# Decoder trunk on eight cores: gMLP norm split over three engines, x loaded in quarters, and work moved between stages

## The edit

The normalisation of `v` in gMLP was three operations of VectorE on one buffer; now ScalarE scales and shifts by rstd and -mean*rstd, VectorE multiplies by the gain and GpSimd adds the bias, over four buffers (three of them the tiles `sq`). Two buffers take turns for most of the mixed results. Eight instead of six of the `gl` tokens stand ahead of the last `u`, and `wsb` is made before them. At the start, x arrives in four loads per tile instead of one, ScalarE makes the first rotary table after the first norm's statistics instead of before it, the first projection waits for h chunk by chunk, and GpSimd issues five of its first eight weight loads later. In the attention part the taps of conv half 0, tile 0, stand ahead of the projections of (a, 1), the diagonals are made in eight portions of four at other places, and the query masks in two halves. In the dense part the residual addition of w_out's tile 3 goes from w_up's first four steps, two chunks each, to every second step of w_up, one chunk each, all on GpSimd; VectorE's share of the other tiles comes one step later; the h of tile 1 is made under w_down of tile 0 instead of under w_up, those of tiles 2 and 3 some steps later than before under the same w_down; and SyncE issues each store of x three steps later.

```diff
@@ -283,7 +283,7 @@
         prod = tile_(mix, "prod", 64)
-        tile_(mix, "gap1", 16)
+        nmr = tile_(mix, "nmr", 16)
@@ -349,7 +349,7 @@
         ld_c, ld_f, ld_p, ld_pos, ld_ind, ld_g, ld_pw = [sig(n) for n in ("ld_c", "ld_f", "ld_p", "ld_pos", "ld_ind", "ld_g", "ld_pw")]
-        ld_xst = [sig("ld_xst%d" % i) for i in range(2)]
+        ld_xst = [[sig("ld_xst%d_%d" % (i, c)) for c in range(4)] for i in range(2)]
         ld_x = [sig("ld_x%d" % i) for i in range(NT)]
@@ -413,6 +423,8 @@
         ROT_LAG = 2
+        STORE_LAG = 3
+        GL_EARLY = 8
@@ -423,7 +435,7 @@
-            first = norm_x(0, ("xq", "xs", "xr", "xo")) + [("lam",)]
+            first = norm_x(0, ("xq", "xs", "xr")) + [("tab",)] + norm_x(0, ("xo",)) + [("lam",)]
             for t in range(NT):
@@ -439,18 +451,16 @@
                 if t == 3:
-                    first += [("gl", n) for n in range(6)]
+                    first += [("wsb",)] + [("gl", n) for n in range(GL_EARLY)]
                 first += [("u", t, 1)]
...
             mixes = [("mm", t, cc) for t in range(NT) for cc in range(2)]
-            norms = [("gl", n) for n in range(6, 16)]
+            norms = [("gl", n) for n in range(GL_EARLY, 16)]
             for n, tok in enumerate([("cga", cc, t) for cc in range(2) for t in range(NT)]):
                 first += [tok] + norms[2 * n:2 * n + 2]
-                if n == 1:
-                    first.append(("wsb",))
                 if n == 5:
@@ -466,8 +476,9 @@
             fill["a", 0] = proj_part("d", 0)
-            fill["d", 0] = proj_part("a", 1)
-            fill["d", 0] += [("dc", 0, t, i) for t in range(NT) for i in range(8)]
+            fill["d", 0] = [("dc", 0, 0, i) for i in range(8)] + proj_part("a", 1)
+            fill["d", 0] += [("dc", 0, t, i) for t in range(1, NT) for i in range(8)]
             fill["a", 1] = proj_part("d", 1)
@@ -497,11 +508,11 @@
                         if qt + 2 < NT:
-                            slots[i - 1].append(("qm", c, qt + 2))
+                            chain(i - 1, [("qm", c, qt + 2, half) for half in range(2)], (0, 1))
                     if g == "d" and hh == 0 and qt == 0:
-                        slots[i - 3].append(("qm", c, 1))
+                        chain(i - 4, [("qm", c, 1, half) for half in range(2)], (0, 1))
                     if g == "d" and hh == 0 and qt == 0:
-                        slots[ATT_AT[u + (0,)] - 3].append(("qm", c, 0))
+                        chain(ATT_AT[u + (0,)] - 9, [("qm", c, 0, half) for half in range(2)], (0, 3))
                     if g == "a" and c == 1:
@@ -533,11 +544,9 @@
                     i += 6
-                for cc in range(2):
-                    i = place_of("dc", cc, 0, 0)
-                    if cc > 0:
-                        i = max(i, place_of("dc", 0, NT - 1, 7) + 11)
-                    chain(i - 9, [("diag", cc, k) for k in range(4)], (0, 2, 2, 2))
+                for cc, g in enumerate("aa"):
+                    i = [i for i, st in enumerate(ATT) if st[:2] == (g, cc)][0]
+                    chain(i + 7, [("diag", cc, k) for k in range(8)], (0, 3, 3, 3, 3, 3, 3, 3))
                 return slots
@@ -675,8 +684,8 @@
-        def h_ready(l, t):
-            return nout.at(0, "x", t, 7) if l == 0 else hout.at(("n", l, t), 7)
+        def h_ready(l, t, c=7):
+            return nout.at(0, "x", t, c) if l == 0 else hout.at(("n", l, t), c)
@@ -740,10 +749,11 @@
                 place(YSTAT, n0 + c // 2 + 1, ("o", t, c))
-                place(RESID, n0 + 4 + c // 2, ("o", t, c))
+                place(RESID, n0 + 4 + c // 2 if t < NT - 1 else STEP_OF["U", 0, 1 + 2 * c], ("o", t, c))
             place(RSY, n0 + 4, ("o", t))
-        for t, q0, r0, h0, per in ((0, ("O", 1, 2), ("O", 2, 2), ("O", 2, 3), 2), (1, ("O", 2, 2), ("O", 3, 2), ("U", 0, 1), 1), (2, ("U", 0, 6), ("U", 0, 19), ("D", 0, 0), 2), (3, ("D", 0, 0), ("D", 0, 5), ("D", 0, 6), 2)):
+        for t, q0, r0, h0, per in ((0, ("O", 1, 2), ("O", 2, 2), ("O", 2, 3), 2), (1, ("O", 2, 2), ("O", 3, 2), ("D", 0, 0), 4), (2, ("U", 0, 6), ("D", 0, 2), ("D", 0, 3), 2), (3, ("D", 0, 2), ("D", 0, 7), ("D", 0, 7), 2)):
             for c in range(8):
@@ -822,8 +832,11 @@
                 e.wait_ge(*w_loaded(l, g, c, kind))
-                e.wait_ge(*h_ready(l, t))
+                if (g, c, kind) != ("a", 0, "k"):
+                    e.wait_ge(*h_ready(l, t))
             for kc in range(4 * part, 4 * part + 4):
+                if (g, c, kind) == ("a", 0, "k"):
+                    e.wait_ge(*h_ready(l, t, kc))
                 i = e.matmul(PS.of("proj", *key), lhsT=W(g, c, kind)[:, kc, :], rhs=hT[:, kc, sl(t)], start=kc == 0, stop=kc == 7)
@@ -938,7 +951,7 @@
                 n = t * 4 + s4
-                e.wait_ge(*vln.at(l, n))
+                e.wait_ge(*vadd.at(l, n))
                 for hh in range(2):
@@ -953,7 +966,7 @@
             bank = PS.of("dc", l, cc, t)
-            e.wait_ge(*dia.at(l, cc, part // 2))
+            e.wait_ge(*dia.at(l, cc, part))
             for k in range(4 * part, min(31, 4 * part + 4)):
@@ -1126,8 +1139,8 @@
             for c in range(8):
-                if c == 0:
-                    e.wait_ge(*ld_xst[t % 2].at(t))
+                if c % 2 == 0:
+                    e.wait_ge(*ld_xst[t % 2][c // 2].at(t))
                 if t > 0:
@@ -1193,6 +1206,9 @@
                 act_norm_rs(e, 0, "x", a[0])
+            if kind == "tab" and l == 0:
+                act_tables(e, 0)
+                e.wait_ge(*ld_p.at())
             if kind == "dtab" and l == 0:
@@ -1231,6 +1247,12 @@
                 e.activation(out=rsd[:, half], in_=rsd[:, half], func=AF.Exp, scale=-0.5).then_inc(*ln2.tick(l, "exp", *a))
+            if kind == "gl":
+                n = a[0]
+                e.wait_ge(*lnb.at(l, n // 8))
+                if n >= 4:
+                    e.wait_ge(*vadd.at(l, n - 4))
+                e.activation(out=VT[n % 4], in_=vgl[:, n, :], func=AF.Identity, scale=rsd[:, n:n + 1], bias=nmr[:, n:n + 1]).then_inc(*vnm.tick(l, n))
             if kind == "ns":
@@ -1270,7 +1292,7 @@
-            return xad_v.at(l, grp, t, c) if grp == "o" and c % 2 == 1 else xad_p.at(l, grp, t, c)
+            return xad_v.at(l, grp, t, c) if grp == "o" and t < NT - 1 and c % 2 == 1 else xad_p.at(l, grp, t, c)
@@ -1383,8 +1405,6 @@
         def scalar_program(e):
-            act_tables(e, 0)
-            e.wait_ge(*ld_p.at())
             for l in range(L):
@@ -1494,13 +1514,13 @@
-        def dve_qmask(e, l, c, qt):
+        def dve_qmask(e, l, c, qt, half):
             e.wait_ge(*qkr.at(l, "d", c, "q", qt, 0))
...
                 e.wait_ge(*score.at(l, *last_step(("d", c - 1, qt + 2, 1))))
-            for g in range(4):
+            for g in (2 * half, 2 * half + 1):
                 e.tensor_scalar(out=Qm[:, qt % 2, g, :], in0=Qd[:, qt, :], scalar1=GMASK[:, g:g + 1], scalar2=None, op0=ALU.mult).then_inc(*qms.tick(l, c, qt, g))
@@ -1537,25 +1557,24 @@
+        def dve_ln_bias(e, l, half):
+            h = slice(8 * half, 8 * half + 8)
+            e.wait_ge(*ln2.at(l, "exp", half))
+            e.scalar_tensor_tensor(out=nmr[:, h], in0=mv[:, h, 0], scalar=-1.0, in1=rsd[:, h], op0=ALU.mult, op1=ALU.mult).then_inc(*lnb.tick(l, half))
         def dve_vln(e, l, n):
...
                 e.wait_ge(*ld_g.at(l))
-            else:
-                e.wait_ge(*vln.at(l, n - 1))
-            if n % 8 == 0:
-                e.wait_ge(*ln2.at(l, "exp", n // 8))
-            e.tensor_scalar(out=vtmp, in0=vgl[:, n, :], scalar1=mv[:, n, 0:1], scalar2=rsd[:, n:n + 1], op0=ALU.subtract, op1=ALU.mult).then_inc(*vln.tick(l, n, 0))
-            e.wait_ge(*vln.at(l, n, 0))
-            e.tensor_tensor(out=vtmp, in0=vtmp, in1=glnb[:, 0, :], op=ALU.mult).then_inc(*vln.tick(l, n, 1))
-            e.wait_ge(*vln.at(l, n, 1))
-            e.tensor_tensor(out=vgl[:, n, :], in0=vtmp, in1=glnb[:, 1, :], op=ALU.add).then_inc(*vln.tick(l, n))
+            e.wait_ge(*vnm.at(l, n))
+            e.tensor_tensor(out=VT[n % 4], in0=VT[n % 4], in1=glnb[:, 0, :], op=ALU.mult).then_inc(*vln.tick(l, n))
...
                 x_gone(e, l, 1)
-            for k in range(8 * part, min(31, 8 * part + 8)):
+            for k in range(4 * part, min(31, 4 * part + 4)):
                 i = e.tensor_scalar(out=diag[:, k, :], in0=IDENT, scalar1=wdw[:, l, cc, k:k + 1], scalar2=0.5, op0=ALU.mult, op1=ALU.mult)
@@ -1585,6 +1604,8 @@
                 dve_bn(e, l, *a)
+            if kind == "rsd":
+                dve_ln_bias(e, l, *a)
             if kind == "gl":
@@ -1605,9 +1626,11 @@
                 e.wait_ge(*mmix.at(l, t, cc))
-                if (t, cc) != (0, 0):
-                    e.wait_ge(*mixm.at(l, *((t, 0) if cc else (t - 1, 1))))
-                e.tensor_tensor(out=stmp, in0=PS.of("mm", l, t, cc), in1=gb[:, cc, :], op=ALU.add).then_inc(*smx.tick(l, t, cc))
+                n = 2 * t + cc
+                n -= 2 if n <= 6 else 1
+                if n >= 0:
```

(50 more changed lines are left out.)

## The program it belongs to

```python
for i in range(DEPTH):
    h = rms_norm(x, pre_mix_norm[i])
    z_a, z_b, z_c, z_d = jnp.split(h @ w_in[i], [3 * GW, 5 * GW, 7 * GW], axis=-1)   # GW = 256
    out_a = rms_norm(merge_heads(moba_attention(rope(q_a), rope(k_a), v_a)), out_norm_a[i])
    u, v = jnp.split(jax.nn.gelu(z_b), 2, axis=-1)                     # gMLP
    v = layer_norm(v, gmlp_ln_g[i], gmlp_ln_b[i])
    s = jnp.einsum("hij,bnjhd->bnihd", tril(gmlp_ws[i]), v_in_chunks_of_128) + gmlp_bs[i]
    out_b = rms_norm(u * s, out_norm_b[i])
    a, g = jnp.split(z_c, 2, axis=-1)
    y = causal_dwconv(a * jax.nn.sigmoid(g), conv_dw_w[i], conv_dw_b[i])    # width 31
    out_c = rms_norm(silu(layer_norm(y, ...)) @ conv_pw_w[i] + conv_pw_b[i], out_norm_c[i])
    out_d = diff_attention(...)            # two softmax maps per head, 32 features each
    y = jnp.concatenate([out_a, out_b, out_c, out_d], axis=-1) @ w_out[i]
    x = x + rms_norm(y, post_mix_norm[i])
    u = causal_dwconv(rms_norm(x, pre_ffn_norm[i]) @ w_up[i], ffn_conv_w[i], ffn_conv_b[i])  # width 3
    g, val = jnp.split(u, 2, axis=-1)
    x = x + rms_norm((jax.nn.gelu(g) * val) @ w_down[i], post_ffn_norm[i])
    gate = jax.nn.sigmoid(rms_norm(x, pe_gate_norm[i]) @ w_pe_gate[i])
    x = x + gate * (p[i] @ w_pe_proj[i])
```

## Where the time went without the edit

| quantity | value |
|---|---|
| time, median of 3 runs | 2470.53 us (lowest 2469.31) |
| the profiled execution: time, span of the slowest core | 2465.37 us, 2463.8 us |
| granted TensorE clock, the eight cores | 0.967 to 0.975 |
| busy share of the span: PE, DVE, ACT, POOL | 88%, 58%, 57%, 37% |
| chain that ended last: PE, issue, DVE, ACT, POOL, DMA | 52%, 13%, 13%, 9%, 8%, 5% |
| 0 to 60 us (first norms and projections): PE, DVE, ACT busy | 25.10, 30.96, 29.16 us |
| 60 to 130 us (projections, gMLP): PE, DVE, ACT busy | 54.64, 45.45, 34.48 us; clock 0.90 |
| 240 to 300 us (attention d, projections of a 1): PE, DVE, ACT busy | 42.23, 42.49, 29.71 us; clock 0.86 |
| 1200 to 1240 us (gate steps of layer 0): PE busy, DMA share | 30.63 us, 0.87 |
| 2080 to 2380 us (w_up and w_down of layer 1): PE busy | 290.55 us |

### One profiled run, no edit

How to read it: one execution, slowest core, us unless ns; L and a number is a source line. 1 busy time by engine, 2 the same in 40 slices (tenths; PEclk the granted TensorE clock), 3 DMA queues, 4 the chain that set the end, 5 groups by cost and what they waited for, 6 DMA issues and landing times.

```text
span 2463.8 us, 40475 instructions; the slowest of 8 cores (2449.7 to 2463.8 us)
## 1 busy us (share of the span) xinstructions
PE 2160.5 (88%) x11344; PEld 1002.7 (41%) x11344; DVE 1426.1 (58%) x2189; ACT 1404.9 (57%) x2205; POOL 920.9 (37%) x939
## 2 busy tenths in 40 slices
PE   4777798888799999999888778988897999999998
PEld 2433444333344434444344334444343443444443
DVE  5654724654684846666576546255547758374746
ACT  4536577787464736454452556768864646273733
POOL 3332302244741715252513322032456326061613
PEclk9989999999899999999999899999998999999999
DMA  7424363622145454443633335245222644544425
GB/s 196 104 33 78 57 86 50 118 78 78 58 136 166 136 154 149 136 147 117 154 122 57 46 69 86 43 78 99 69 77 83 175 137 135 175 138 146 141 97 180
DMA packets 66945, 270.11 MB, mean 110 GB/s; under 512 B 8144, under 2 KB 9936, under 8 KB 62576
## 3 DMA queue, kind: packets, MB, share of 16 engines
q1 hardware_dynamic: 53728, 210.30, 26.4%
q0 software_dynamic: 13008, 57.22, 15.5%
HBM read 305.83 MB, written 57.67 MB: 148 GB/s over the span
## 4 chain that ended last, share of the span: by engine, by line
PE 52%; issue 13%; DVE 13%; ACT 9%; POOL 8%; DMA 5%; DVEq 0%; ACTq 0%; POOLq 0%; SPq 0%
PE psp L1079 12%; PE psp L1089 10%; PE psp L890 6%; PE psp L909 5%; POOL yt L1836 4%; PE psp L959 3%; PE psp L827 3%; POOL fT L1849 3%; PE psp L1068 3%; PE psp L849 2%; ACT P L1172 2%; DMA wgs<-wgt_s 2%; DVE tap L1677 2%; PE psp L1100 2%; PE psp L815 2%
## 5 line engine op out<-in xcount | busy, mean ns | idle before, releaser
L1079 PE MATMUL psp<-hT_sb,wups 128*128 128x512 bf16 x2816 | 638.9, 383 | 32.3 <-DVE tap L1679 26.5
L1172 ACT ACTIVATE P<-psp 128x1024 bf16<-128x1024 f32 x480 | 416.4, 891 | 195.9 <-PE psp L892 110.7
L1079 PEld LDWEIGHTS psp<-hT_sb,wups 128*128 128x128 bf16 x2816 | 272.1, 98 | 383.2 <-issue 76.5
L1089 PE MATMUL psp<-fT,wdns 128*128 128x512 bf16 x1408 | 314.9, 379 | 9.5 <-POOL fT L1849 6.4
L1677 DVE SCALAR_TENSOR_TENSOR tap<-psp,pv_sb,tap 128x511 f32<-128x511 f32 x352 | 262.4, 745 | 76.1 <-ACT tap L1378 65.0
L1378 ACT ACTIVATE tap<-psp,pv_sb 128x512 f32<-128x512 f32 x352 | 268.8, 774 | 36.8 <-PE psp L1079 34.2
L1679 DVE SCALAR_TENSOR_TENSOR tap<-psp,pv_sb,tap 128x510 f32<-128x510 f32 x352 | 263.3, 748 | 38.1 <-DVE tap L1677 1.8
L1849 POOL TENSOR_TENSOR fT<-tap 128x512 bf16<-128x512 f32 x176 | 226.2, 1287 | 88.5 <-ACT tap L1383 82.6
L1304 ACT ACTIVATE sq<-psp 128x512 bf16<-128x512 f32 x128 | 76.0, 596 | 295.1 <-PE psp L1089 255.9
L1669 DVE TENSOR_SCALAR yt<-psp,pv_sb 128x512 f32<-128x512 f32 x96 | 71.8, 748 | 265.6 <-ACT sq L1304 265.6
L1836 POOL TENSOR_TENSOR yt<-yt,rsY 128x512 f32<-128x512 f32 x128 | 171.5, 1346 | 132.6 <-ACT rsY L1309 132.6
(11 more groups left out here) (179 smaller groups left out, 3015.3 us busy)
## 6 DMA issues: line engine op xcount, KB each, us to landing
wups<-wup_s SPq DMA_DIRECT2D x176, 512.0 KB, 3.6
wdns<-wdn_s SPq DMA_DIRECT2D x64, 704.0 KB, 4.2
wup_s<-w_up POOLq DMA_DIRECT2D x44, 512.0 KB, 9.0
wgs<-wgt_s SPq DMA_DIRECT2D x32, 512.0 KB, 5.0
wdn_s<-w_down POOLq DMA_DIRECT2D x16, 704.0 KB, 9.3
ws<-w_in POOLq DMA_DIRECT2D x40, 256.0 KB, 7.9
xst<-xT SPq DMA_DIRECT2D x4, 2048.0 KB, 12.9
x<-xT SPq DMA_DIRECT2D x4, 2048.0 KB, 9.7
```

The source lines that it names most:

```text
L1079: i = e.matmul(pair[:, gi, :], lhsT=wups[n % 3][:, kc, gi, :], rhs=hT[:, kc, sl(t)], start=kc == 0, stop=kc == 7)
L1089: i = e.matmul(bank, lhsT=wdns[n % 2][:, j, :], rhs=fT[:, j, :], start=j == 0, stop=j == NJ - 1)
L1172: e.activation(out=p_slot(st)[:, :, c0:512], in_=PS.of("s", l, *st)[:, :, c0:512], func=AF.Exp, scale=0.125 if st[0] == "a" else DSCALE).t ...
```

## Timing with the edit

Faster: a run takes 4.6% less time than it did.

The kernel with the change takes 2354.56 us (median; 2353.68 to 2360.49) beside 2471.5 us for the kernel before in the same comparison: a ratio of 0.9543, 95% interval 0.9528 to 0.9558, or 117 us less. The forecast of 2433 us (2400 to 2468) had the direction and about a third of the size. In some executions of either kernel the cores of one die show a lower granted clock and a longer time; they are left out of every median here. The profiled execution of the changed kernel took 2354.06 us, its slowest core 2352.5 us; that of the kernel before took 2465.37 us, so what the two traces can account for is 111 us.

What follows compares the result with a forecast made beforehand. TensorE was taken to bound the kernel, busy 2160.5 of 2463.8 us, with only its idle time to win. The terms summed to 45 us, less 8 us for reappearing idle time, giving 2433 us, range 2400 to 2468.

Steps and rivals of the forecast that it cites:

- The start: Ahead of the first projection: x in quarters, squares first and h chunk by chunk shorten TensorE's waits; 10 us.
- gMLP: Each pass over v loses two VectorE operations, and wsb comes before the norms; 13 us in both layers.
- Rotary table and taps: Projections wait 30.1 us for the rotary step; eight portions of taps fill that place; 11 us in both layers.
- w_up: TensorE waits 26.5 us for taps on VectorE; only tile 0 loses h and residual work; 6 us.
- Gate weights: Wait of 20.5 us; a later store lets SyncE issue the load about 1 us sooner, transfer stays; 5 us.
- The discount of 8 us: Taken off the 45 us sum of all terms, because part of an idle time reappears at the next wait.
- The strongest way to the other side: GpSimd becomes the late link at gMLP's biases and under w_up, about 2495 us; chance of over 2% slower 0.06.

## Afterwards

### Why the prediction was right in direction and wrong in size

**The cause of the 117 us.** TensorE stood less for results that VectorE made late, and behind those waits it no longer ran its matmuls at half clock. Three parts of the change carry nearly all of it. Undoing each alone in the changed kernel (2354.56 us) brought back 35.9 us for the placing of residual additions and h, 34.6 us for the order of taps, diagonals and masks, and 24.5 us for the gMLP norm and wsb; stores at their own steps brought back 6.5 us. Together that is 101.5 of 117 us; no run isolates the rest. The forecast was 37 us less, and it gave its greatest chance, 0.62, to a time within 2%; measured were 4.6% less.

**Only idle time was priced, and too low; the clock was left out.** I took TensorE's idle time as all that could be won, and counted 37 us of it. In the traces the idle time fell by 77.1 us on the mean core (302.1 to 225.0), and the time by 111.6. The other 34.5 us are the same matmuls at a higher clock: the time with the clock granted at half rate (1.2 instead of 2.4 GHz) fell from 147.8 to 48.3 us. So of the 74 us that the forecast missed in these traces, 40 are idle time and 34 the clock. The trace of the kernel before shows how an idle time is paid twice, in PE's instructions in order of time (start, us, what, number, idle before and what ended it):

```profile
244.84 1.87 PE L827 MATMUL psp<-hT_sb,ws 128*128 128x512 bf16 x4 [8.69 <-DVE t L1444]
...
249.18 1.89 PE L827 MATMUL psp<-hT_sb,ws 128*128 128x512 bf16 x8
```

TensorE had waited 8.69 us; the next four matmuls took 1.87 us, where eight take 1.89 us at the full clock 4 us later. The granted clock of 240 to 250 us is 0.66. With the attention order undone in the changed kernel the first phase of d took 13.8 us longer in layer 0, of which only about 7 us were idle time, and half clock went from 0.9 to 17.9 us there. The Trainium skill, "TensorE: Matmul & The Clock Gate", section "HAM oscillation — how this bites in real kernels", puts the extra time of such a stretch at its length times (1 − 1.2/2.4), so half of it. The traces agree for the stretches in which matmuls ran, which fell from 113.5 to 40.8 us at half clock: half of that difference is 36 us, and 34.5 were won. By all the time at half clock it would be 50 us, which is too much, since TensorE was idle for part of that time. The profile before had shown it: the granted clock was 0.90 and 0.86 in the stretches with the gMLP and rotary waits.

**The start: 10 us forecast, 0.3 us measured.** The forecast let squares and h of the first tile of x come earlier, by loading x in quarters and taking the squares ahead of the rotary table. The first projection does begin 8.5 us earlier (28.4 instead of 36.9 us on the mean core). But the projections of the second tile begin at 55.7 instead of 55.5 us, and the conv gate at 103.0 instead of 103.3 us. ScalarE executes in order: the rotary table that was taken from before the first squares now stands behind them, ahead of the squares of the second tile, and those stand ahead of the first copy of a projection (`zb`), which TensorE needs. ScalarE in the changed kernel, then TensorE's matmul behind the copy, in order of time:

```profile
27.91 1.28 ACT L1152 ACT_TABLE_LOAD   x1
29.20 1.91 ACT L1152 ACTIVATE rope<-ropev 128x2048 bf16<-128x2048 f32 x1
...
36.63 3.21 ACT L1146 ACTIVATE xsqs<-xst 128x512 bf16<-128x512 f32 x6
41.62 1.15 ACT L1146 ACTIVATE xsqs<-xst 128x512 bf16<-128x512 f32 x2 [1.79 <-DMA xst<-xT]
42.68 1.06 ACT L1165 ACTIVATE zb<-psp 128x512 bf16<-128x512 f32 x2
```

```profile
43.40 0.58 PE L849 MATMUL psp<-zb,cmat_sb 128*128 128x512 bf16 x1 [5.72 <-ACT zb L1165]
```

The same two steps of ScalarE in the kernel before:

```profile
37.57 4.26 ACT L1133 ACTIVATE xsqs<-xst 128x512 bf16<-128x512 f32 x8
41.74 1.10 ACT L1152 ACTIVATE zb<-psp 128x512 bf16<-128x512 f32 x2
```

So the copy comes no earlier, 42.68 instead of 41.74 us, and TensorE stood 5.72 us for it. Of that delay 1.79 us are the last quarter of the second tile of x, issued at 9.74 us and landed 31.74 us later. The failed step is that an earlier first matmul was booked as an earlier end, without what ScalarE still had to do before the next one. No run undoes the start alone, so this is read from the traces and not shown by an experiment. A smaller slip: VectorE's tables end at 21.6 us in both kernels, not at about 23.

**gMLP: 13 us forecast, 24.5 us measured.** The forecast had the mixing matmuls wait less for `wsb` (their weights), which is now made ahead of the norm, and VectorE lose two of three operations of each pass. The mechanism was right. TensorE waited 11.0 us in layer 0 for wsb behind the norm's passes on VectorE, that wait is gone, and it came back at 11.0 us with the whole gMLP part undone. Too small was the term: I took 13 of the 17.9 us of wait and no clock. How much of it is the early wsb and how much the split of the norm no run separates. The stretch from the first conv gate to attention went from 48.0 to 36.1 us in layer 0, with 10 us less idle time. Its row of busy times (PE, PEld, DVE, ACT, POOL, then PEclk, DMA share, GB/s) in the kernel before:

```profile
103.00:151.00 48.00, 32.96 (x176) 14.48 (x174) 36.93 (x78) 9.29 (x16) 10.69 (x16) 0.84 0.40 73
```

The clock of 0.84 became 1.00 in the changed kernel.

**Rotary table and taps: 11 us forecast, 34.6 us for the whole part, 22.0 us for the order of the taps alone.** The forecast had eight portions of taps fill the place where TensorE waits for the rotary step and its table's reload. Again the mechanism was right: with only the taps put back behind the projections, TensorE waited 13.7 us in layer 0's first phase of d for the rotary step. The term was too small by the clock (17.1 and 15.8 us at half rate in that phase of the two layers, against 0.9 and 2.1 in the changed kernel) and by the diagonals and masks, which I did not price: what the whole part brought back beyond the taps alone puts them at 12.6 us by the medians and 8 us on the mean core.

**w_up: 6 us forecast, 35.9 us measured with the placing of residual additions and h undone together.** This is the largest miss, and a row that I did not read had it. I looked at what TensorE waits for (26.5 us for taps, in 25 pieces) and took it for VectorE's load, of which only tile 0 would lose any. Eight more h operations among the taps in each layer are load, and putting them back alone cost only 4.4 us. Putting back the residual pieces alone cost 29.9 us. VectorE, in order, stood at 24 of its 32 additions until GpSimd had made the product, 59.7 us in the kernel before, and at 16 of 24 for 20.7 us in the changed one; what stood behind it, the taps and the copies of w_out's results, came late. I had also counted nothing for w_out's own tiles, which got 10.7 us shorter. With the residual pieces put back but VectorE's additions left one step later, 16.3 us were lost instead of 29.9. So the later step is worth 13.6 us, and spreading tile 3 over w_up, all on GpSimd, the other 16.3 us.

**Gate weights: 5 us forecast, 6.5 us measured.** This term was right: with the stores at their own steps the wait is 19.4 us, with them later 8.1 us, and the load takes 5.3 and 5.0 us from issue to landing.

**The discount of 8 us.** I took it off because an idle time tends to reappear at the next wait. With each part undone alone the loss appeared in its own stages, and all other stages together moved by 3 us at most; only the start behaved as I had expected of all.

**The strongest way to the other side** was GpSimd as the late link under w_up and in gMLP. I counted 16 added residual operations (21 us); the traces have 8, 104 additions of GpSimd to x against 96. Its busy time rose by 38 us in all, but in the first 22 steps of w_up its work is spread, and PE's waits for its products fT fell from 6.4 to 3.4 us. The bias additions of gMLP took 0.84 us each and no wait of TensorE names them.

### What to carry to other kernels

A long wait of TensorE can be worth more than its length. Behind the waits of 8.5 to 11 us here matmuls ran at half clock; add half of the time that they do so, which the clock row and the first matmuls after the wait show. Where an engine that is not the bottleneck works in order for it, read that engine's own waits too: one addition that stands for another engine's product holds all that is queued behind it, and placing it one step later gave 13.6 us here. An earlier start counts only if what the other engines have to do before the second tile comes earlier as well; work that is moved from before the first tile to before the second is still in the way.

### What was unexpected of the hardware

The residual addition on VectorE, two float32 inputs of 128x512 in SBUF, takes 0.68 us at best, but 1.34 us in the median of the kernel before and 1.60 us in that of the changed one; a product of h goes up to 1.76 us from 0.74. The columns are least, median and greatest in ns; the first row is of the kernel before, the second of the changed one.

```profile
L1656 DVE TENSOR_TENSOR x<-x,yt x32: 680/1343/1605, 601.4 to 1898.3; 128x512 f32<-128x512 f32 x32
```

```profile
L1679 DVE TENSOR_TENSOR x<-x,yt x24: 678/1598/1607, 569.9 to 1776.4; 128x512 f32<-128x512 f32 x24
```

The length goes by GpSimd. In the kernel before the 12 additions of which less than 0.5 us overlaps an operation of GpSimd took 0.68 to 0.69 us, and the other 20 took 1.08 to 1.61 us; in the changed kernel it is 8 additions of 0.68 to 0.69 us and 16 of 1.08 to 1.61 us. GpSimd's own additions to x take up to 1.82 us in the changed kernel instead of 1.27 in the median. The Trainium skill, "SBUF — State Buffer", section "Who interferes with whom", has a VectorE instruction with two SBUF inputs contend with a GpSimd instruction that reads SBUF. These rows agree; the taps, whose first input comes from PSUM, stay at 0.75 us in the mean. No run here takes GpSimd's work away, so that the two engines hold each other up is what the overlap suggests and the page says, and not shown by an experiment.
